# Recurrence of a hybrid decoder layer: both heads of a pair in one chain, chunks of 32 tokens instead of 16

### What does this kernel compute?

```python
def wkv_scan(r, decay, k, v, kk, a, s0):
    def step(S, inp):
        r_t, w_t, k_t, v_t, kk_t, a_t = inp
        sa = jnp.einsum('bhvk,bhk->bhv', S, kk_t)
        S = (S * w_t[:, :, None, :] - sa[..., None] * (kk_t * a_t)[:, :, None, :]
             + v_t[..., None] * k_t[:, :, None, :])
        return S, jnp.einsum('bhvk,bhk->bhv', S, r_t)
    ...
def rwkv_branch(...):
    z = p_shift + (prev - p_shift) * mu
    r, k, v, xw, xa = jnp.split(z, _splits(RWKV_SIZES), axis=-1)
    wl = -jax.nn.softplus(-(w0 + jnp.tanh(xw) @ w_lora_w)) - 0.5
    decay = jnp.exp(-jnp.exp(wl))
    a = jax.nn.sigmoid(a0 + xa @ w_lora_a)
    kk = k * k_k                                   # by heads
    kk = kk * lax.rsqrt(jnp.maximum(jnp.sum(kk * kk, axis=-1, keepdims=True), 1e-24))
    k = k * (1.0 + (a - 1.0) * k_a)
    y, s_new = wkv_scan(r, decay, k, v, kk, a, s0)
    y = (y - mean) * lax.rsqrt(var + LN_X_EPS) * ln_w + ln_b
    y = y + jnp.sum(r * k * r_k, axis=-1, keepdims=True) * v
```

### Which lines change?

The chunk grows from 16 to 32 tokens (`CH = 32`), so there are 8 chunks of the prompt; the first starts from a zero state, so that seven scan steps are left of 16. The inverse is still made by squaring within 16 tokens (`SUB = 16`), and two new rounds (m, r4) with the transposed inverse and the corner block join two halves of 16 to 32. Both heads go through the same rounds: a round has 40 tile products instead of twice 20, and one VectorE or ScalarE operation of 384 columns instead of two of 192. P and Q are made from 32-row strips, each strip's result in a bank of its own, without the masked copies. The norm of the keys of all 16 heads is summed, rooted and inverted once ahead of the pairs. The low-rank products are done in the same block as the recurrence, with their weights loaded at the start of the shift projection. The gate's 32 pieces are placed anew.

```diff
-CH = 16
+CH = 32
+SUB = 16
...
+                sp.dma_start(lora[0:64, :], a["w_lora_w"][0]).then_inc(lora_in, 16)   # in project_shift
+                sp.dma_start(lora[64:128, :], a["w_lora_a"][0]).then_inc(lora_in, 16)
...
-    low_rank()          # a block of its own, with its own loads
...
+                def extend(out, power):
+                    for e, j, ej, rows_ in tiles():
+                        mm(bank[out][rows_, 64 * ej:64 * ej + 32], NP[rows_, power, ej, 0:32], RR[rows_, ej, 0, :], start=True, stop=True)
+                    for e, j, ej, rows_ in tiles():
+                        last = mm(bank[out][rows_, 64 * ej + 32:64 * ej + 64], RR[rows_, ej, 0, :], NP[rows_, power, ej, 0:32], start=True, stop=True)
+                    return last
...
                 def turn(p, first, final):     # TensorE
-                    for e in range(2):
-                        ... gram, gate 2, n1, mv, gate 1, n2, r1, gate 1, n3, r2, gate 1, r3, gate 1,
-                        ... za, zv, gate 1, rhat, p0, q0, gate 1, p1, q1, y
-                    for c in range(16):
-                        ... scan c, read c, gate 1
+                    ... gram, gate 2, centre, n1, mv, rows0, gate 2, r1, n2, rows1, gate 1, n3, r2, rows2, gate 1,
+                    ... r3, spread, gate 1
+                    pe.wait_ge(DV.sem, DV.at("r3", p))
+                    settled(pe)
+                    for q in range(4):
+                        for r in range(4):
+                            ej = 3 * (q // 2) + q % 2
+                            last = mm(bank[0][strip(r), 32 * q:32 * q + 32], GE[strip(r), q, :], RR[strip(r), ej, 0, :], start=True, stop=True)
+                    PE.done("m", last)
+                    ... norms of the next pair, gate 1, r4, gate 2, za, zv, gate 2, pq(0), gate 2
+                    for c in range(1, NCH):
+                        if c == 1:
+                            pe.wait_ge(DV.sem, DV.at("wm", p))
+                            pe.wait_ge(AC.sem, AC.at("pqa", p))
+                        else:
+                            pe.wait_ge(DV.sem, DV.at(f"state{c - 1}", p))
+                        ... scan c; then pq(1) at 1, sample_factors at 2, read_out at 3, sample at 4,
+                        ... bonus, rows3 and reads at 5, read, turned_s and states at 7
+                        gate(p, 12 + 2 * c, 2)
...
                 def turn(p, first, final):     # VectorE
+                    ... wm
+                    if not first:
+                        norm_root(p - 1)       # four reciprocals of 80 columns
+                    if not final:
+                        inverse_sides(p + 1)
+                    ... then the scan: advance(c), settle(c), with the rest of the next pair between
```

More of the change, by code:

```diff
@@ L1626, in _layer, with recurrence @@
     ringflat = ring_of(recurrent, "ring_recurrence")
-    def low_rank():
+    def recurrence():
         v = Carve(ringflat)
[L1630 to L1658, removed]
@@ L1660, in _layer @@
-    low_rank()
[L1667 to L1674, removed]
-        tm = v(4, 3, P)
[L1676 to L1682, removed]
-        v2 = Carve(work, rwkv_work)
[L1684 to L1688, removed]
+        lg, before, to_end, dec, inv, rk, kr, k2, kk, bb = (v(NT) for _ in range(10))
@@ new lines, in recurrence @@
+        yc, yq, y, bonv, bon, Rh = (v(NT) for _ in range(6))
+        AR = v(2, NT)
+        bT, kT, bE, kE = (v(NT) for _ in range(4))
+        tm = v(4, 3, P)
+        GM = v(6, 160)
+        GE = v(4, 32)
+        spare = v.at
+        NP = v(2, 6, 64)
+        RR = v(6, 2, 32)
+        M1 = v(4, 32)
+        Z = v(6, P)
+        Bm = v(2, 256)
+        squares = ringflat[:, spare:spare + 8 * NT].rearrange("p (a b) -> p a b", b=NT)
+        assert v.at == spare + 8 * NT
+        dend = v(16)
@@ L1715, in recurrence @@
[L1715 to L1718, removed]
+        tanhed, made, taken = sem("lr_tanh"), sem("lr_made"), sem("lr_taken")
+        keysq, keysum, keymax, keyroot, picked = (sem(f"rw_{n}") for n in ("keysq", "keysum", "keymax", "keyroot", "picked"))
@@ L1722, in recurrence @@
+        AC2 = Steps(sem("rw_act_next"), ["dec", "inv", "before", "to_end", "bonus", "tm3", "states"])
         AC3 = Steps(sem("rw_act_norm"), ["lnroot"])
[L1723 to L1729, removed]
@@ L1741, in tiles, with half, strip @@
-        def tiles():
[L1743 to L1749, removed]
+        halves = const("halves")
+        def half(e):
+            return slice(64 * e, 64 * e + 64)
+        def strip(r):
+            return slice(32 * r, 32 * r + 32)
@@ L1817, in norms, with key_sums @@
+                def key_sums():
+                    for p in range(NPAIR):
+                        if p % 4 == 0:
+                            pe.wait_ge(keysq, p // 4 + 1)
+                        a_, _ = CONST["headsum"]
+                        pick = cst[:, a_ + 14 - 2 * p:a_ + 30 - 2 * p]
+                        last = mm(bank[4][0:16, 0:NT], pick, squares[:, p, :], start=p == 0, stop=p == NPAIR - 1)
+                    last.then_inc(keysum, 1)
                 def norms(p):
-                    pe.wait_ge(DV2.sem, DV2.at("kk0sq", p))
@@ new lines, in pq @@
+                def pq(j):
+                    each = [(strip(r), half(e), 3 * e + j, bank[r]) for e in range(2) for r in range(4)]
+                    for rows_, h, ej, to in each:
+                        mm(to[h, 0:HD], Z[rows_, ej, 0:HD], tm[rows_, 1, j, h], start=True, stop=True)
+                    for rows_, h, ej, to in each:
+                        mm(to[h, HD:P], tm[rows_, 2, j, h], tm[rows_, 3, j, h], start=True, stop=False)
+                    for rows_, h, ej, to in each:
+                        last = mm(to[h, HD:P], tm[rows_, 1, j, h], Z[rows_, ej, HD:P], start=False, stop=True)
+                    return last
@@ new lines, in read_out @@
+                def read_out():
+                    for j in range(3):
+                        each = [(strip(r), half(e), 3 * e + j, bank[r]) for e in range(2) for r in range(4 if j < 2 else 2)]
+                        for rows_, h, ej, to in each:
+                            mm(to[h, 32 * j:32 * j + 32], Z[rows_, ej, 0:HD], kind(ej, 1, rows_), start=True, stop=True)
+                        for rows_, h, ej, to in each:
+                            mm(to[h, 96 + 32 * j:128 + 32 * j], tm[rows_, 3, j, h], kind(ej, 3, rows_), start=True, stop=False)
+                        for rows_, h, ej, to in each:
+                            last = mm(to[h, 96 + 32 * j:128 + 32 * j], Z[rows_, ej, HD:P], kind(ej, 1, rows_), start=False, stop=True)
+                    return last
@@ new lines, in sample_factors @@
+                def sample_factors():
+                    each = [(strip(r), half(e), e, bank[4 + r]) for e in range(2) for r in range(2)]
+                    for rows_, h, e, to in each:
+                        mm(to[h, 0:256], Z[rows_, 3 * e + 2, 0:HD], Bm[rows_, e, :], start=True, stop=True)
+                    for rows_, h, e, to in each:
+                        mm(to[h, 256:512], tm[rows_, 2, 2, h], Vm[rows_, e, :], start=True, stop=False)
+                    for rows_, h, e, to in each:
+                        last = mm(to[h, 256:512], tm[rows_, 1, 2, h], Wm[rows_, e, :], start=False, stop=True)
+                    return last
@@ new lines, in read_state @@
+                def read_state(p, cs):
+                    for c in cs:
+                        for e in range(2):
+                            h = half(e)
+                            last = mm(bank[3][h, c * CH:(c + 1) * CH], state(c)[h, :], Rh[h, c * CH:(c + 1) * CH], start=True, stop=True)
+                    return last
+                def turn(p, first, final):
+                    pe.wait_ge(DV2.sem, DV2.at("ready", p))
+                    pe.wait_ge(AC2.sem, AC2.at("states", p))
+                    settled(pe)
+                    for j in range(3):
+                        for k, (weights, moving) in enumerate(((bT, AR), (kT, AR), (AR[:, 0, :], bT))):
+                            for e in range(2):
+                                h = half(e)
@@ L1888, in turn @@
                                         last = mm(out, weights[h, js], moving[h, js], start=True, stop=True)
-                        PE.done(f"gram{e}", last)
-                        if e == 0 and not first:
-                            spread(p - 1)
-                        gate(p, g0, 2)
-                        pe.wait_ge(DV.sem, DV.at(f"gram{e}", p))
-                        if e == 1:
-                            pe.wait_ge(AC.sem, AC.at("y0", p))
-                        settled(pe)
-                        for j, r in tiles():
-                            mm(bank[5][r, 64 * j:64 * j + 32], kind(j, 0, r), kind(j, 4, r), start=True, stop=True)
@@ L1908, in turn @@
-                        PE.done(f"mv{e}", last)
-                        gate(p, g0 + 2, 1)
-                        pe.wait_ge(AC.sem, AC.at(f"n1_{e}", p))
```

(161 more changed lines are left out.)

759 lines of the change are left out of this document (347 added, 412 removed).

### Where does the old version spend its time?

One profiled execution on the slowest core, in us unless ns is written; L12 is line 12 of the kernel. 1 busy time (PEld: TensorE's weight loads), 2 busy tenths in 40 slices (PEclk: granted clock), 3 DMA queues, 4 the chain that ended last, 5 costly groups with the idle time before them and its releaser, 6 DMA issues. The chain is left out here.

```text
span 2803.9 us, 59631 instructions
## 1 busy us (share of the span) xinstructions
PE 2497.1 (89%) x23034; PEld 2230.7 (80%) x23034; DVE 1385.8 (49%) x2701; ACT 1009.3 (36%) x1982; POOL 466.0 (17%) x653
## 2 busy tenths in 40 slices
PE   6897998587779959989987979899999999999898
PEld 3895887244479947767766979799999999999898
DVE  4552333133335436666655544476666334666532
ACT  3333443244433333333332432244443322444332
POOL 0002333566400022322331000000000000000000
PEclk9997999688989969989988989899999999999999
DMA  4843333788665312212222754244443444444443
GB/s 152 282 136 121 88 91 79 245 295 292 212 190 149 95 40 49 51 44 52 51 50 88 232 139 159 69 149 147 152 151 122 153 149 141 145 147 147 129 158 105
DMA packets 370466, 381.75 MB, mean 136 GB/s; under 512 B 37690, under 2 KB 329613, under 8 KB 368985
## 3 DMA queue, kind: packets, MB, share of 16 engines
q1 hardware_dynamic: 363956, 358.77, 41.8%
q0 software_dynamic: 1872, 15.73, 1.5%
q10 hardware_dynamic: 4438, 4.40, 0.6%
HBM read 359.15 MB, written 27.94 MB: 138 GB/s over the span
## 5 line engine op out<-in xcount | busy, mean ns | idle before, releaser
L228 DVE TENSOR_TENSOR ffn_lo<-ffn_raw,ffn_hi 128x1024 fp32r<-128x1024 f32 x264 | 319.5, 1223 | 365.6 <-ACT ffn_hi L224 365.3
L224 ACT CAST ffn_hi<-ffn_raw 128x1024 fp32r<-128x1024 f32 x264 | 275.6, 1048 | 558.1 <-PE banks L340 525.6
L340 PE MATMUL banks<-n_hi,ffn_hi 128*128 128x320 f32 x1408 | 437.5, 311 | 15.8 <-DVE ffn_lo L228 15.8
L340 PE MATMUL banks<-n_lo_ffn,ffn_hi 128*128 128x320 f32 x1408 | 436.4, 310 | 0.0
L340 PE MATMUL banks<-n_hi,ffn_lo 128*128 128x320 f32 x1408 | 436.3, 310 | 0.0
L340 PEld LDWEIGHTS banks<-n_hi,ffn_hi 128*128 128x128 f32 x1408 | 265.6, 189 | 17.3 <-issue 17.1
L340 PEld LDWEIGHTS banks<-n_lo_ffn,ffn_hi 128*128 128x128 f32 x1408 | 265.5, 189 | 0.0
L340 PEld LDWEIGHTS banks<-n_hi,ffn_lo 128*128 128x128 f32 x1408 | 265.4, 188 | 0.0
L340 PE MATMUL banks<-g_hi,ffn_hi 128*128 128x320 f32 x704 | 220.1, 313 | 13.5 <-DVE ffn_lo L228 13.5
L340 PE MATMUL banks<-g_lo,ffn_hi 128*128 128x320 f32 x704 | 219.3, 312 | 0.0
L340 PE MATMUL banks<-g_hi,ffn_lo 128*128 128x320 f32 x704 | 219.2, 311 | 0.0
(11 more groups left out here) (453 smaller groups left out, 5835.0 us busy)
## 6 DMA issues: line engine op xcount, KB each, us to landing
ffn_raw<-w_up SPq DMA_DIRECT2D x176, 512.0 KB, 3.6
ffn_raw<-w_down SPq DMA_DIRECT2D x88, 512.0 KB, 3.6
ring_attention<-cache_kv_sel SPq DMA_DIRECT2D x96, 256.0 KB, 4.4
shift_raw<-w_in SPq DMA_DIRECT2D x48, 512.0 KB, 3.6
qkv_raw<-w_in SPq DMA_DIRECT2D x40, 512.0 KB, 4.5
ring_attention<-w_in SPq DMA_DIRECT2D x64, 256.0 KB, 2.9
xT<-cache_kv_cmp SPq DMA_DIRECT2D x64, 256.0 KB, 4.7
work<-cache_kv_cmp SPq DMA_DIRECT2D x64, 256.0 KB, 5.5
```

The lines of the kernel that those rows point to most:

```text
L224: self.nc.scalar.copy(self.hi[:, j % 4, :, 0:n], self.raw[:, j % 4, :, 0:n]).then_inc(self.rounded, 1)
L228: self.nc.vector.tensor_tensor(self.lo[:, j % 4, :, 0:n], self.raw[:, j % 4, :, 0:n], self.hi[:, j % 4, :, 0:n].bitcast(F32), ALU.subtract ...
L340: ins = nc.tensor.matmul(out, lhs, rhs, start=first and n == 0, stop=last and n == 2)
```

### What were the times without the change?

| | before |
| --- | --- |
| time, median of 3 runs | 2805.05 us |
| span of the profiled execution | 2803.9 us |
| PE busy, share of the span | 2497.1 us, 89% |
| VectorE (DVE) busy | 1385.8 us, 49% |
| ScalarE (ACT) busy | 1009.3 us, 36% |
| GpSimd (POOL) busy | 466.0 us, 17% |
| low-rank stage: its first DMA issue, its last activation | 986.7, 999.8 us |
| recurrence: its first and its last VectorE operation | 1001.8, 1529.7 us |
| granted clock of TensorE in 50 us stretches, 1000 to 1550 us | 0.62 to 0.99 of full speed |

### What happened to the run time?

The edit saved 3.8% of the run time.

The changed kernel takes 2695.48 us, the median of four runs (2687.07 to 2702.42), against 2803.32 us before in the same comparison: a ratio of 0.9618, 95% interval 0.9588 to 0.9648, or 108 us less. The profiled execution after is the shortest of the four, with a span of 2685.3 us. The forecast of 2638 us counted on 167 us less; the time lies above the stated range of 2590 to 2690 us.

The account below looks back on a forecast made before the run. The prediction took a chain between TensorE and VectorE, not one full engine, to bound the recurrence. With 20 us less a pair, 160 us in eight, and 7 us at the entry: 2805 - 160 - 7 = 2638 us, range 2590 to 2690 us.

Parts of the forecast that it names:

- the first part of a pair: From a pair's Gram mask to its scan: run once with twice the tiles, mostly latency and gate pieces, 21 us instead of 37.
- the step to the next pair: From the last scan step to the next pair's Gram mask: was to shrink from 6 to about 4 us.
- the scan: A pair's scan steps: seven remain, each with two gate pieces, 2.6 us each, 18 us instead of 21.
- the entry: Ahead of the pairs: TensorE's 8.65 us wait for low-rank weights goes, new key squares stand against it; 7 us saved.
- bound by a chain between TensorE and VectorE: In the recurrence before the change: this chain, not one full engine, bounds a pair of about 63 us.
- The output norm's reciprocals ahead of the scan: Right ahead of a pair's scan on VectorE: 1 us of waiting, counted inside the scan's 18 us.
- The way to a slower kernel: In the recurrence: longer rounds idle TensorE, clock stays low, pair 65 us or more, about 2820 us; slower had chance 0.03.

### Why the prediction missed, and where the 108 us came from

The change was forecast at 2638 us, 167 us less than before, in a range of 2590 to 2690 us. Measured were 2695.5 us, 108 us less than before. The direction was right; the size was too large by more than half.

The largest part of the gain that the runs can price is the smaller number of dependent scan steps, seven instead of 16 for each pair of heads. With each step of the changed kernel done twice, 56 more in all, it took 2748.4 us, 0.95 us for each. Some of that is a lower granted clock (0.87 instead of 0.95 between 1050 and 1400 us); in two pairs at full clock in both traces an added step cost 0.63 us. So nine steps fewer in each of eight pairs come to 45 to 68 us, an estimate, since steps were added to the changed kernel and not given back to it as they were. The kernel before points the same way: a step with its reading took 1.3 us there, 0.44 us of it a piece of the gate's products that the changed kernel keeps in other places, and nine of the rest in eight pairs are 63 us. Doing the nine rounds of the inverse for one head after the other again, with the same matmuls, took 2719.1 us, so one chain for both heads is worth 24 us. Issuing the products for P, Q and the reading twice cost 74 us in the kernel before and 64 us in the changed one; as the clock fell in the second alone, what their new form gives is not shown. The granted clock of the recurrence rose from 0.91 to 0.94; even if all its work went with the clock, that is 17 of the 107 us by which the eight pairs became shorter between the traces. The two new rounds and the second inverse, which cost something, were not priced alone, so the shares need not add up. The entry, from the last matmul of the shift projection to the first Gram mask, gave another 13 us.

In the traces the forecast went astray in two of its terms. Over eight pairs the first part of a pair gave some 42 us less than forecast and the step to the next pair 28 us less; the scan gave 16 us more and the entry 6 us more. That makes 119 us, which is what lies between the two traces.

Point by point:

- **The first part of a pair, up to the first scan step, was to take 21 us; it takes 28.0.** This is the main term that failed: "most of a round is latency and gate pieces", so that one chain with twice the tiles would cost little more than half of two chains. TensorE's stops inside a round's products were put at nothing. At 28.0 us instead of 38.8 the first part gave 11 us a pair where 16 were counted on. In the changed kernel's first parts TensorE nowhere waits over 0.15 us for another engine. It stops inside a round's products, often with 126 to 128 matmuls from one stop to the next, for example four times between 1116 and 1128 us, for 0.7 to 1.3 us. Each such stop of over 0.5 us ends 1.25 to 1.6 us after the end of a 16 KB packet of the instruction queue. The stops are 4.9 us of a first part (41.5 us in the recurrence, against 27.0 before). Another 1.9 us of the mean come from two of six pairs that had a granted clock of 0.75 and 0.82 there; the four at full clock took 26.1 us. Without both it would be some 21 us (an estimate: other waits might then show). It is the number of instructions that costs: issuing 1280 of the small tile matmuls a second time cost 46.5 us, part of it by a granted clock of 0.85 instead of 0.95; giving the same matmuls twice the columns, with no instruction more, cost nothing (2692.7 us). Both heads in one round halve the number of rounds and leave the number of instructions as it was, and the second inverse and the strips add to it: TensorE has 24632 matmuls in the program instead of 23034.
- **The step to the next pair was to shrink from 6 to 4 us; it grew from a mean of 4.3 to 5.8 us.** The second term that failed. The 6 us was read from a single pair, the longest of seven. Four gate pieces now stand behind the last scan step, 1.8 us at full clock.
- **The recurrence was called bound by a chain between TensorE and VectorE.** Only in part. A scan step does cost 0.63 to 0.95 us, so the chain counts there. But nine more rounds of the inverse cost 0.33 us each, and a slower array slows the kernel before: with two thirds of the gate's matmuls left out there, its granted clock fell from 0.92 to 0.64 and it took 53 us more.
- **The scan was to take 18 us instead of 21; it takes 16.0.** The direction held, and it gave more than the forecast, although P and Q of the second half, the samples' factors and the reading moved into it.
- **The output norm's reciprocals ahead of the scan were to cost 1 us of waiting.** From the end of the rounds to the first scan operation VectorE takes 4.2 us with them, but none of TensorE's waits in the recurrence is put down to them; it has gate pieces and P and Q to do meanwhile.
- **The entry was to give 7 us; it gave 13.** TensorE's wait there is 2.4 us instead of the 8.65 it spent on the low-rank weights, which is 6 of the 13. The rest was not priced: masks and a block change are gone, and the key squares came in.
- **The way to a slower kernel, the granted clock staying low, did not come.** It was 0.95 between 1050 and 1400 us, 0.92 before. The danger was real, though, as the two slow first parts and the runs with the thinner gate show.

### What carries over to other kernels?

Count TensorE's instructions as well as its columns. Where a stage is made of 32 x 32 products, a merged round saves its latency and none of its instructions; price such a stage by matmuls as well (here 3.5 to 4.5 us for 126 to 128 of them where they come one after the other at full clock), and prefer fewer and wider products to more and shorter ones. Be slow to take away wide independent matmuls between the rounds: with two thirds of them left out the clock fell and the changed kernel's stops grew from 41.5 to 47.4 us, and the kernel before became slower. When a run adds or removes work to find its price, compare the granted clock of the two traces before reading the difference: here added tiles, scan steps and factor products all lowered it, and what that cost is part of their prices.

### What did the runs show of the hardware?

- The number of packets of the instruction queue (q8), 16 KB each, went with the number of TensorE's matmuls in the recurrence: 1280 more raised it from 160 to 170, and 512 fewer, in the runs with the thinner gate, lowered it from 160 to 156 and from 148 to 144, which is 128 matmuls for a packet. Within the changed kernel's recurrence there were 77 packets for 9730 matmuls, 126 for each; over its whole program there were 160 for 24632, 154 for each. All 28 stops of TensorE of over 0.5 us in that recurrence ended 1.25 to 1.6 us after the end of a packet (the packets beside the four stops above took 0.90 to 1.04 us). In the kernel before about half of its 20 such stops did. That the stops are a wait for these packets is the author's reading. Stops of the changed kernel that followed each other directly had 126 to 128 matmuls between them and came 3.5 to 4.5 us apart at full clock, so none of these stretches of the changed kernel was faster than 27 ns a matmul, though the tiles between the stops start about 10 ns apart.
- Twice the columns in 1280 matmuls of 32 columns cost no measurable time in the rounds of the changed kernel (2692.7 against 2695.5 us, with some 11 us either way).
- The granted clock changed with work that looks like mere filling: with 64 of the gate's 96 matmuls of each pair left out it was 0.68 instead of 0.95 in one kernel and 0.64 instead of 0.92 in the other, and the kernels took 2 us and 53 us more.
- Matmuls added to the changed kernel didn't raise it in any run. Means between 1050 and 1400 us, changed kernel:

| what the run changed | granted clock | time |
| --- | --- | --- |
| nothing | 0.95 | 2695.5 us |
| 1280 tile matmuls issued twice | 0.85 | 2742.0 us |
| the same matmuls twice as wide | 0.95 | 2692.7 us |
| one head's rounds after the other's | 0.92 | 2719.1 us |
| each scan step twice | 0.87 | 2748.4 us |
| products for P, Q and the reading twice | 0.86 | 2759.1 us |
| two of the gate's three passes left out | 0.68 | 2697.4 us |
